# Feed-forward of a streaming encoder step: up projection as seven block products, down projection as a phase of its own

## The diff under test

- The up projection of blocks 2 to 21 is cut 2 x 2 x 2: tokens into two groups of 576 (`PLACE` lays even tiles into one, odd tiles into the other, the last tile half and half), inputs into two halves of 512, outputs into a and b. Seven products replace eight (`PRODUCTS`). Four sums of activation blocks are made once a layer, four sums of weight blocks in each block, all by VectorE, and each is split into high and low parts.
- Each product is two PSUM results of 256 and 320 columns. VectorE adds them together into `u`; ScalarE takes only the first (`keep_s1`).
- Blocks 0 and 1 are projected in the ordinary way in groups of 256 and 320 columns, while the sums are made.
- The gate goes to DRAM (`g_mid`). After the last block, the down projection runs over pairs of blocks: gate and weights are read back, split, and two blocks accumulate in PSUM before VectorE adds.
- The residual goes to DRAM (`x_mid`), is read back in the down phase, scaled and added in the second pair.

```diff
-    ORDER0 = ((0, 0), (0, 1), (1, 0), (1, 1), (0, 2), (1, 2))
+    STD = 2
+    LOOP = NJ - STD - 2
+    ORDER0 = ((1, 0), (1, 1), (0, 0), (0, 1), (1, 2), (1, 3), (0, 2), (0, 3))
+    PAIRS = NJ // 2
+    PLACE = (0, 576, 128, 704, 256, 832, 384, 960)
+    WIDTH = (256, 320)
+    X11, X12, X21, X22 = ([x[:, 4 * kh:4 * kh + 4, 576 * g:576 * g + 576] for x in (xTh, xTl)] for kh, g in ((0, 0), (0, 1), (1, 0), (1, 1)))
+    T1x = X12
+    A11, A12, S2, S3, A22, S1, S4 = range(7)
+    PRODUCTS = ((A11, X11), (A12, X21), (S2, T2x), (S3, T3x), (A22, T4x), (S1, T1x), (S4, X22))
+    FREED = (-8, -7, -6, -4, -2, -1, 0, None, None, 1, 2, 3, 4, 5)
...
 # TensorE
+            def products(j, first=False):
+                jj = j - STD
+                for i, (s, x) in enumerate(PRODUCTS):
+                    pe.wait_ge(wl, 7 * jj + s + 1)
...
+                    for p in range(2):
+                        q = 2 * i + p
...
+                        n, at = WIDTH[p], AT[p]
+                        for k in range(4):
+                            ks = slice(k * P, k * P + P)
+                            last = mm3(nc, PS[:, q % 7, 0:n], (W7[:, s, 0, ks], W7[:, s, 1, ks]), (x[0][:, k, at:at + n], x[1][:, k, at:at + n]),
+                                       k == 0, k == 3)
+                        last.then_inc(pr, 1)
...
-            with pe.Fori(0, (NJ - 4) // 2) as r:
-                up(2 * r + 1)
-                down(2 * r, 0)
-                up(2 * r + 2)
-                down(2 * r + 1, 1)
...
+            products(2, True)
+            with pe.Fori(0, LOOP) as r:
+                products(r + 3)
+            products(LAST)
+            down(0, 0)
+            down(1, 1)
+            with pe.Fori(0, (PAIRS - 5) // 2) as r:
+                down(2 * r + 2, 0)
+                down(2 * r + 3, 1)
+            down(PAIRS - 3, 0)
...
 # VectorE
+            x12, x11, x22, x21 = T4f[:, 1], T3f[:, 0], T2f[:, 0], T4f[:, 0]
+            sums(x22, f32(X22[0]), f32(X22[1]), ALU.add)
+            dve.wait_ge(xj, 1)
+            sums(T3f[:, 1], x22, x12, ALU.subtract)
+            dve.wait_ge(xj, 2)
+            sums(t1[:], x12, x11, ALU.subtract, tq)
+            sums(T2f[:, 1], x22, t1[:], ALU.subtract, tq)
+            sums(x21, f32(X21[0]), f32(X21[1]), ALU.add)
+            sums(T4f[:, 1], x21, T2f[:, 1], ALU.subtract, tq)
...
+            def window(j, nxt=True):
+                take_11(j, 0)
+                take_11(j, 1)
+                take_u2(j, 0)
+                take_u2(j, 1)
+                if nxt:
+                    w_sum(j + 1, 0)
+                take_u3(j, 0)
+                if nxt:
+                    w_sum(j + 1, 1)
+                take_u3(j, 1)
+                if nxt:
+                    w_sum(j + 1, 2)
+                take_21(j, 0)
+                if nxt:
+                    w_sum(j + 1, 3)
+                take_21(j, 1)
...
+            def window_end(j):
+                take_12(j, 0)
+                conv(j, 1, 1)
+                take_12(j, 1)
+                conv(j, 1, 0)
+                conv(j, 0, 1)
+                conv(j, 0, 0)
+                gate(j)
...
+            for ab in (1, 0):
+                conv(0, ab, 1)
+                conv(0, ab, 0)
+            gate(0)
+            for n, (x, full) in enumerate(((T3x, T3f), (T2x, T2f), (T4x, T4f))):
+                t_lo(n, x, full[:, 1])
+            for n in range(4):
+                w_sum(2, n)
+            for ab in (1, 0):
+                conv(1, ab, 1)
+                conv(1, ab, 0)
+            gate(1)
+            t_lo(3, T1x, t1[:])
+            window(2, False)
+            take_p5(2)
+            for n in range(4):
+                w_sum(3, n)
+            window_end(2)
+            with dve.Fori(0, LOOP) as r:
+                window(r + 3)
+                take_p5(r + 3)
+                window_end(r + 3)
...
 # DMA
+            def load_pair(p):
+                sp.wait_ge(dlp, 2 * p)
+                sp.wait_ge(dlv, 2 * p)
+                sp.wait_ge(gst, 32 * p + 32)
+                for i, (dl, gl) in enumerate(((d0l, g0l), (d1l, g1l))):
+                    sp.dma_start(draw[i][:], A["w_down"][layer, 2 * p + i]).then_inc(dl, 16)
+                    sp.dma_start(graw[i][:], A["g_mid"][layer][2 * p + i]).then_inc(gl, 16)
```

More of the change, by code:

```diff
@@ L924, in __init__ @@
     def __init__(self, c, layer, base):
-        self.c, self.layer, self.base, self.size = c, layer, base, 96256
+        self.c, self.layer, self.base, self.size = c, layer, base, 99008
         tag = f"tk{layer}_"
@@ L2010, in phase_trunk @@
[L2010 to L2019, removed]
+    W7 = m.at(tag + "w7", 16384, [P, 7, 2, 512], R)
@@ new lines, in phase_trunk @@
+    t1 = m.at(tag + "t1", 32768, [P, 4, 576])
+    u = m.at(tag + "u", 45056, [P, 2, UW])
+    old = m.at(tag + "old", 54432, [P, 2, NJ * 16])
+    new = m.at(tag + "new", 57248, [P, 2, NJ * 18])
+    T4 = m.at(tag + "t4", 60416, [P, 2, 4, 576], R)
+    s1 = m.at(tag + "s1", 78848, [P, 2, 320])
+    wraw = m.at(tag + "wraw", 81920, [P, 2, D])
+    Sw = m.at(tag + "sums", 90112, [P, 4, 512])
+    mx8 = m.at(tag + "mixT_last", 90112, [P, 2, KD, P], R)
+    cw = m.at(tag + "cw", 98304, [P, 2, NJ * 4])
@@ L2082, in by_k, with placed, mixT, from_k @@
         return ap.rearrange("p (k n) -> p k n", n=P)
+    PLACE = (0, 576, 128, 704, 256, 832, 384, 960)
+    def placed(x, ks, t):
+        if t < TP:
+            return x[:, ks, PLACE[t]:PLACE[t] + P]
+        return x[:, ks, :].rearrange("p k (g n) -> p k g n", g=2)[:, :, :, 512:576]
+    def mixT(part, ks, t):
+        return (xTh, xTl)[part][:, ks, PLACE[t]:PLACE[t] + P] if t < TP else mx8[:, part, ks]
+    def from_k(ap, t):
+        return by_k(ap) if t < TP else ap.rearrange("p (k g n) -> p k g n", g=2, n=64)
+    WIDTH = (256, 320)
+    AT = (0, 256)
+    prompt_u = lambda ab, p, g: u[:, ab, 2 + 512 * p:514 + 512 * p].rearrange("p (s g n) -> p s g n", s=2, g=2)[:, :, g]
+    sample_u = lambda ab, g: u[:, ab, US:].rearrange("p (b t) -> p b t", b=NB)[:, 4 * g:4 * g + 4, 2:]
+    as_prompt = lambda ap: ap[:, 0:256].rearrange("p (s n) -> p s n", s=2)
+    as_sample = lambda ap: ap[:, 256:320].rearrange("p (b t) -> p b t", b=4)
+    def to_u(ab, p, g, op):
+        last = op(prompt_u(ab, p, g), as_prompt)
+        return op(sample_u(ab, g), as_sample) if p else last
+    X11, X12, X21, X22 = ([x[:, 4 * kh:4 * kh + 4, 576 * g:576 * g + 576] for x in (xTh, xTl)] for kh, g in ((0, 0), (0, 1), (1, 0), (1, 1)))
+    T1x = X12
+    T2x, T3x, T4x = ([x[:, hl_] for hl_ in range(2)] for x in (T2, T3, T4))
+    A11, A12, S2, S3, A22, S1, S4 = range(7)
+    PRODUCTS = ((A11, X11), (A12, X21), (S2, T2x), (S3, T3x), (A22, T4x), (S1, T1x), (S4, X22))
+    FREED = (-8, -7, -6, -4, -2, -1, 0, None, None, 1, 2, 3, 4, 5)
     if True:
@@ L2086, in _, with raw, keep_x, store_g @@
         def _(sp):
+            def raw(j, order=(0, 1)):
+                for ab in order:
+                    sp.dma_start(wraw[:, ab, :], pick(A["w_up"][layer, :, ab], j)).then_inc(lab[ab], 16)
+            def keep_x(t):
+                sp.wait_ge(mnorm.xr, t + 1)
+                sp.dma_start(A["x_mid"][layer][t], XM[:, t, :]).then_inc(xk, 16)
+            def store_g(j):
+                sp.wait_ge(gr, j + 1)
+                sp.dma_start(pick(A["g_mid"][layer], j), gf[:]).then_inc(gst, 16)
+            def next_raw(w):
+                sp.wait_ge(wl, 7 * (w - STD) + 5)
+                sp.wait_ge(sd, 4 * (w - STD) + 4)
+                raw(w + 1)
             for k in range(4, KD):
@@ L2091, in _ @@
             sp.wait_ge(L.out1, 64 * (2 if layer == 0 else 1))
[L2092 to L2095, removed]
+            raw(0, (1, 0))
             for t in range(NT):
@@ L2105, in _ @@
                         sp.dma_start(mgb[:, half, :], A[n][layer].partition_broadcast(P)).then_inc(gl_, 16)
+                if t >= 4:
+                    keep_x(t - 4)
             sp.wait_ge(om, NT)
             sp.dma_start(old[:], A["conv_old"][layer]).then_inc(cl, 16)
[L2109 to L2114, removed]
@@ L2116, in _ @@
-            pairs(sp, step)
-            step(LAST, 1)
-            sp.wait_ge(um, 6 * NJ)
+            sp.dma_start(cw[:], A["conv_w"][layer]).then_inc(cl, 16)
+            for t in range(NT - 4, NT):
+                keep_x(t)
+            for ab in (1, 0):
+                sp.wait_ge(us, 2 - ab)
+                raw(1, (ab,))
+            sp.wait_ge(us, 4)
+            raw(2)
+            store_g(0)
+            store_g(1)
+            next_raw(2)
+            with sp.Fori(0, LOOP) as r:
+                next_raw(r + 3)
+                store_g(r + 2)
@@ new lines, in _ @@
+            sp.dma_start(draw[0][:], A["w_down"][layer, 0]).then_inc(d0l, 16)
+            sp.dma_start(draw[1][:], A["w_down"][layer, 1]).then_inc(d1l, 16)
+            sp.dma_start(graw[0][:], A["g_mid"][layer][0]).then_inc(g0l, 16)
+            store_g(LAST - 1)
+            sp.wait_ge(ev, 14 * (LAST - STD) + 4)
```

(363 more changed lines are left out.)

326 lines of the change are left out of this document (126 added, 200 removed).

## The program it belongs to

```python
def conv_ffn(x, conv_prev, w_up, conv_w, conv_b, w_down):
    u = x @ w_up                                   # 1152 tokens x 1024 -> 2 x 2816
    ue = jnp.concatenate([conv_prev, u], 1)
    c = conv_b
    for j in range(CONV_W):                        # CONV_W = 3, causal, per channel
        c = c + ue[:, j:j + T] * conv_w[j]
    a, b = jnp.split(c, 2, axis=-1)
    return (jax.nn.silu(a) * b) @ w_down, ue[:, -(CONV_W - 1):]

# in each layer
x = layer_norm(DN_ALPHA * x + mixer(x))
x = layer_norm(DN_ALPHA * x + conv_ffn(x))
```

## The kernel as it stood

| | before |
|---|---|
| time, median of 3 executions | 3070.84 us (3068.20 to 3072.16) |
| span of the profiled execution | 3069.3 us |
| TensorE matmul busy | 2923.1 us (95%) |
| VectorE busy | 1668.2 us (54%) |
| ScalarE busy | 1074.0 us (35%) |
| GpSimd busy | 830.4 us (27%) |
| mean granted TensorE clock | 0.980 |
| DMA | 162.65 MB, mean 53 GB/s |

### Profiler output for the unedited kernel

The page is one execution under the profiler, slowest core; times in us unless marked ns, Lnnn a source line. Parts: engine busy times, 40 slices in busy tenths (PEclk is TensorE's granted clock), DMA queues, the critical chain, the costliest instruction groups (busy, mean ns, idle before and its releaser), DMA issues. The chain is left out here.

```text
span 3069.3 us, 42727 instructions
## 1 busy us (share of the span) xinstructions
PE 2923.1 (95%) x15775; PEld 2599.1 (85%) x15775; DVE 1668.2 (54%) x2698; ACT 1074.0 (35%) x2140; POOL 830.4 (27%) x700
## 2 busy tenths in 40 slices
PE   8899799998999999999997998998999999999997
PEld 7455678886899999999996998996899999999996
DVE  3566645656545555555547563445545555555556
ACT  4344533333332232222234563333333222223223
POOL 1245311112232223222235100102232322223224
PEclk9999899998999999999999998998999999999999
DMA  3100531103111111111102101113111111111112
GB/s 121 40 8 13 177 122 35 36 22 129 46 56 41 41 41 41 47 42 41 41 28 88 57 16 40 40 35 129 45 44 47 42 46 43 41 41 41 41 34 81
DMA packets 72745, 162.65 MB, mean 53 GB/s; under 512 B 19530, under 2 KB 34011, under 8 KB 71572
## 3 DMA queue, kind: packets, MB, share of 16 engines
q1 hardware_dynamic: 72628, 161.07, 16.4%
HBM read 146.58 MB, written 15.11 MB: 53 GB/s over the span
## 5 line engine op out<-in xcount | busy, mean ns | idle before, releaser
L135 PE MATMUL psum<-xT_hi,tk_whi 128*128 128x384 f32 x2112 | 711.1, 337 | 7.5 <-ACT tk_u L2392 3.3
L136 PE MATMUL psum<-xT_lo,tk_whi 128*128 128x384 f32 x2112 | 709.7, 336 | 0.0
L137 PE MATMUL psum<-xT_hi,tk_wlo 128*128 128x384 f32 x2112 | 709.7, 336 | 0.0
L2596 DVE TENSOR_TENSOR x_or_mix<-x_or_mix,psum 128x512 f32<-128x512 f32 x684 | 466.0, 688 | 242.6 <-PE psum L137 242.3
L135 PEld LDWEIGHTS psum<-xT_hi,tk_whi 128*128 128x128 f32 x2112 | 397.0, 188 | 11.4 <-ACT tk_u L2395 6.1
L2559 DVE SCALAR_TENSOR_TENSOR tk_c<-tk_u,tk_cw,tk_c 128x1168 f32<-128x1168 f32 x84 | 158.4, 1885 | 447.2 <-ACT tk_c L2403 447.2
L136 PEld LDWEIGHTS psum<-xT_lo,tk_whi 128*128 128x128 f32 x2112 | 397.1, 188 | 1.5
L137 PEld LDWEIGHTS psum<-xT_hi,tk_wlo 128*128 128x128 f32 x2112 | 397.1, 188 | 0.0
L135 PE MATMUL psum<-tk_dhi,tk_gh 128*128 128x512 f32 x756 | 294.7, 390 | 1.7 <-ACT tk_u L2395 1.7
L137 PE MATMUL psum<-tk_dhi,tk_gl 128*128 128x512 f32 x756 | 294.9, 390 | 0.0
L136 PE MATMUL psum<-tk_dlo,tk_gh 128*128 128x512 f32 x756 | 294.9, 390 | 0.0
(11 more groups left out here) (409 smaller groups left out, 5525.9 us busy)
## 6 DMA issues: line engine op xcount, KB each, us to landing
tk_wraw<-in_w_up SPq DMA_DIRECT2D x88, 512.0 KB, 3.6
tk_draw<-in_w_down SPq DMA_DIRECT2D x44, 512.0 KB, 3.6
s_ckv<-in_c_ckv SPq DMA_DIRECT2D x8, 1024.0 KB, 6.4
retw_raw<-in_w_ret SPq DMA_DIRECT2D x32, 256.0 KB, 3.4
tk_mix_wraw<-in_w_out SPq DMA_DIRECT2D x16, 512.0 KB, 4.4
glaw_raw<-in_w_gla SPq DMA_DIRECT2D x32, 192.0 KB, 3.0
x_or_mix<-in_xT SPq DMA_DIRECT2D x9, 512.0 KB, 9.8
tk_xin<-in_x_in SPq DMA_DIRECT2D x9, 512.0 KB, 3.5
```

The source lines that it names most:

```text
L135: nc.tensor.matmul(out, a[0], b[0], start=first, stop=False)
L136: nc.tensor.matmul(out, a[0], b[1], start=False, stop=False)
L137: return nc.tensor.matmul(out, a[1], b[0], start=False, stop=last)
L2596: nc.vector.tensor_tensor(x, x, PS[:, down_bank(n), :], ALU.add).then_inc(ad, 1)
```

## Expected

TensorE's gapless matmuls were taken to set the feed-forward's pace, with VectorE nearly full. A gain of 113 us less about 35 given back leaves 78: 2993 us, 8 times in 10 between 2950 and 3045.

## Measured

The edit saved 2.5% of the run time.

The changed kernel takes 2991.39 us (median, 2989.65 to 2994.18) beside 3069.52 us before: ratio 0.9745, 95% interval 0.9732 to 0.9759, 78 us less. The profiled span fell from 3069.3 to 2987.9 us, by 81.4.

The account below looks back on a forecast made before the run.

Parts of the forecast that it names:

- 40 blocks of products: Feed-forward loop: blocks using seven products fall to 22.1 us each, a gain of 113 us; 125 at most.
- The price of a column: TensorE in the feed-forward loop: a column costs about 0.451 ns at either width, 384 or 512, and narrow matmuls keep it.
- Weight loads hidden behind narrow matmuls: TensorE's products: a 128-column matmul with full weight load takes 0.11 us, under 0.115 for 256 columns, so loads stay hidden.
- VectorE nearly full, but in time: Product blocks: VectorE's work comes to 19 to 20 of 21.8 us, in an order that still fits.
- The strongest way to slower: Product blocks: VectorE's chain, slowed by GpSimd, passes 25 us; nothing is saved, time is 3110 us; slower has chance 0.10.
- Given back at the start: Each layer's start: TensorE stalls 10 to 18 us while VectorE and GpSimd make and split activation sums.
- The turn and the ends: Change to the down phase costs some 5 us a layer, gates and residual read back; the layer's end saves 3.
- the old wait for the last gate: End of the feed-forward: the gate wait of the kernel before goes, saving 3 us.

## Looking back

### Why the prediction was right

The prediction was 2993 us; 2991.39 was measured. The main cause is the one that was forecast: seven products in place of eight take an eighth of the columns off an engine that never waits in this loop, and each of the 40 blocks that use them fell from 24.96 to 22.30 us. Shown by the opposite: with the seventh product of each block computed twice, so that TensorE has eight again, the kernel took 3116.45 us, 125 more, and lay 49 us above the kernel before.

Term by term, on the spans of the profiled executions (3069.3 to 2987.9 us, 81.4 less) and the starts of their matmuls, each rounded:

| term | forecast, us | measured, us |
|---|---|---|
| 40 blocks of products, 24.96 to 22.30 us each | -113 | -106.5 |
| 4 ordinary blocks in narrower matmuls, 24.96 to 25.48 | none | +2.1 |
| start of both layers: the activation sums | +20 to +36 | +25.4 |
| turn to the down phase, both layers | +10 | +9.4 |
| 22 pairs of blocks projected down, 24.57 to 24.48 | none | -1.9 |
| the rest, the ends of the layers among it | -3 or twice that | -9.8 |

That the sum came within 2 us is partly luck. The blocks gave 6.5 us less than forecast and the ordinary blocks cost 2.1 that the forecast had left out; a remainder that was sized at 3 to 6 us and came to 9.8, and a start in the lower half of its range, made that good.

- **The price of a column** was the step that was off. The forecast took 0.451 ns at any width. The starts lie 118.8, 146.7, 173.4 and 227.5 ns apart at 256, 320, 384 and 512 columns: close to a line of 0.42 ns a column and some 11 ns for each matmul. The block of products has 7/8 of the columns but 168 matmuls in place of 144: by that line 20.5 us for columns and 1.8 for matmuls, 22.3. The forecast's 22.1 was near only because it added 0.3 us for VectorE, which costs nothing there.
- **Weight loads hidden behind narrow matmuls**: right. The forecast had a weight load at 0.11 us, just under the price of 256 columns. 256 columns lie on the same line as 384 and 512, so no load sticks out.
- **VectorE nearly full, but in time**: right. It works 18.7 us of a 22.30 us block (19 to 20 were forecast). With three quarters of the product matmuls left out, the block fell only to 20.96 us, VectorE waiting for nothing but ScalarE. The strongest way to slower, VectorE's chain past 25 us, was 4 us away; the chain ends 1.34 us below TensorE's 22.30. Still less work for TensorE, with VectorE's as it is, would win no more than that in a block.
- **Given back at the start**: right in size. The forecast had TensorE stalled for 10 to 18 us a layer while VectorE and GpSimd make the sums of activation blocks; it is 12.1 and 13.3. With the sums left out the kernel took 2965.71 us, 25.7 less, and the waits for GpSimd's weight parts went. Not all of it is stall: in the first layer 9.0 us are waits, and 2.9 are matmuls at the lower clock behind them, 213 ns apart at 256 columns in place of 119. The trace also has VectorE and GpSimd taking turns: a sum of 2,304 columns took 2.56 us unhindered and 7.44 behind GpSimd's. How much of the loss is due to these turns, and how much to the work itself, isn't shown, as no run made the sums on one engine.
- **The turn and the ends**: reading gates and residual back was forecast at some 5 us a layer. The last block of products lasts 2.27 us longer in both layers, with TensorE idle just ahead of the first pair of blocks projected down, whose gates are split then, and the first three pairs lose 1.3 us in the first layer and 3.5 in the second: 9.4 us, near the forecast. The loss of the three pairs is not steady, 0.7 to 3.9 us a layer in the three experiments. The -9.8 us is a remainder and exceeds the 3 us that were allowed for the old wait for the last gate. By the starts of the matmuls it is 5.3 us less waiting at the last blocks of the feed-forwards and 7.4 outside them (0.7 before the first, 4.3 between the two, 2.4 after the last matmul), and 2.9 us given back at the first blocks of the two layers, beyond the sums. No run shows what shortened the stretches outside.

### What to carry to other kernels

Where matmuls follow one another without a gap, an algorithm with fewer columns pays at once, but count columns and matmuls apart: narrower pieces gave back 0.3 of the 2.9 us a block that the saved columns were worth. Then add up the engine that takes the extra sums, waits included, before counting on the next saving: here it came within 6% of TensorE. Work done once at the start of a phase shows in the time as far as TensorE has nothing else to do meanwhile (25.4 us here), and two engines that make sums from SBUF at the same time may take turns instead of sharing it.

### What the runs showed of the hardware that was not expected

VectorE and GpSimd excluded one another for whole instructions while the activation sums were made. GpSimd's two joins ran from 846.62 to 859.33 us; VectorE's sum, begun at 854.30, ended at 861.74, 2.41 us after the second join, about its length unhindered (2.56). In the loop a convolution step, which reads two operands from SBUF, is 1.44 us where no split of GpSimd's is ahead of it and 2.01 or 2.47 where one is, and a GpSimd split of 512 columns, 1.27 us at its fastest, has a median of 2.15 where it reads the sums. The additions with one operand in PSUM show no such stretch: at 256 columns each takes 0.41 to 0.42 us in the loop, beside a split or not. The Trainium skill, in "SBUF — State Buffer", section "SBUF: two separate sides", says that VectorE with two SBUF inputs and a GpSimd operation that reads SBUF take a shared port pair as an exclusive lock for the full instruction, and the loser blocks. The trace agrees: VectorE's sum of 7.44 us is the rest of GpSimd's join and then its own length.

The fixed part of a matmul, about 11 ns, fits all four widths from 256 to 512 columns at a granted clock of 1.00. At the lower level it does not show: with a quarter of the product matmuls, 256 columns start 213 ns apart and 320 columns 267, both 0.83 ns a column. The Trainium skill, in "TensorE: Matmul & The Clock Gate", section "Wait — 56ns, not 53.3ns?", gives, for matmuls back to back at the higher clock, the columns at 2.4 GHz and some 2.5 ns for each matmul, 215.7 ns at 512 columns. The trace has 227.5, so the measured line is used here; what makes up the difference was not tried.
